# The second layer's gate and up products by seven block products in place of eight

### Which function is being tuned?

```python
def swiglu(h, w_gu, w_dn):
    g, u = jnp.split(h @ w_gu, 2, axis=-1)
    return (jax.nn.silu(g) * u) @ w_dn
...
x = post_norm(x, g2 * swiglu(modulate(x, sh2, sc2), w_gate_up[layer], w_down[layer]),
              ln2_w[layer], ln2_b[layer])
```

### Which lines change?

In the second layer, chunks 3 to 10 of the first half and all 11 of the second (19 chunks) are made from blocks of 128 outputs (gate, up) by 512 channels by 256 tokens. Seven products of sums of blocks take the place of eight products of blocks. VectorE makes four sums of weight blocks for each chunk (128x512 each, from SBUF into SBUF, one of them in place in `stage`), and five additions on PSUM results (128x256). Sums of activations are made once, in `t_sums`, and split by `t_highs` and `t_lows`. For these chunks ScalarE makes the seven high parts and POOL the seven low parts. A chunk then takes seven ring slots in place of four, and 84 matmuls of 256 columns.

```diff
+FIRST_FAST = {(DEPTH - 1, 0): 3, (DEPTH - 1, 1): 0}
+STEPS = 7
+BY_DVE = ()
...
+            def fast_low(l, u, g, i):
+
+                pool.wait_ge(ring_used, g - 7)
+                pool.wait_ge(sem("fast_hi"), slots_of((ACT_HIGH, DVE_LOW), g))
+                nc.gpsimd.tensor_tensor(ring_lo[:, g % RING, :], fast_left(u, i), ring_hi[:, g % RING, :].bitcast(F32),
+                                        ALU.subtract).then_inc(w_ready, 1)
...
+                def fast_chunk(g, f):
+
+                    c = fast_number(l, fh, f)
+                    if f >= 2:
+                        need(pe, "hid_ready", l, f0 + f - 1)
+                    elif f == 1:
+                        need(pe, "dn_read", l, 2 * len(tiles_of(l)))
+                    for i, (gu, r) in enumerate(((0, 0), (1, 0), (1, 1), (0, 1), (0, 0), (1, 0), (0, 1))):
+                        slot_wait(pe, g + i)
+                        if c == 0 and i in T_DONE:
+                            need(pe, "t_done", l, T_DONE[i])
+                        if i == 4:
+                            need(pe, "fast_copy", l, c + 1)
+                        elif i > 4:
+                            need(pe, "fast_read", l, 3 * c + i - 3)
+                        b_hi, b_lo = fast_right(i)
+                        for k in range(4):
+                            w = slice(k * P, (k + 1) * P)
+                            mm = joined(fast_bank(l, fh, f, gu, r), ring_hi[:, (g + i) % RING, w], ring_lo[:, (g + i) % RING, w],
+                                        b_hi[:, k, :], b_lo[:, k, :], i < 4 and k == 0, k == 3)
+                        mm.then_inc(ring_used, 1)
...
+            def fast_highs(l, fh, f):
+
+                g, u = gu_slot(l, fh, f), UNIT0[(l, f"gu{fh}")] + f
+                c = fast_number(l, fh, f)
+                unit_wait(act, u)
+                for i in range(STEPS):
+                    act.wait_ge(ring_used, g + i - 7)
+                    if i in SUM_STEP:
+                        need(act, "fast_sum", l, 4 * c + SUM_STEP[i])
+                    a.activation(ring_hi[:, (g + i) % RING, :], fast_left(u, i), ACT.Copy).then_inc(sem("fast_hi"), 1)
+                    if i == 0 and f and is_fast(l, fh, f - 1):
+                        fast_copy(l, fh, f - 1)
...
+                if (l, fh) == (DEPTH - 1, 0):
+                    t_highs(l)
                 for f in range(HALF):
+                    if f < HALF - 1 and is_fast(l, fh, f + 1):
+                        fast_highs(l, fh, f + 1)
...
+            def t_sums():
+
+                k0, k1 = slice(0, 512), slice(512, D)
+                for j in range(2):
+                    done(v.tensor_tensor(h_more[j][:, k1], h_more[j][:, k1], h_more[j][:, k0], ALU.subtract), "t_ready")
+                for j in range(2):
+                    done(v.tensor_tensor(h_more[j][:, k0], h_more[j][:, k0], hbuf[:, j, k0], ALU.subtract), "t_ready")
+                for j in range(2):
+                    ins = v.tensor_tensor(hbuf[:, j, k0], hbuf[:, j, k0], h_more[j][:, k1], ALU.add)
+                done(ins, "t_ready")
+                done(v.tensor_tensor(hbuf[:, :, k1], hbuf[:, :, k1], hbuf[:, :, k0], ALU.subtract), "t_ready")
...
+            def fast_sum(l, fh, f, n):
...
+                if n == 0:
+                    ins = v.tensor_tensor(s1, a21, a22, ALU.add)
+                elif n == 1:
+                    ins = v.tensor_tensor(a21, a11, a21, ALU.subtract)
+                elif n == 2:
+                    ins = v.tensor_tensor(s2, s1, a11, ALU.subtract)
+                else:
+                    ins = v.tensor_tensor(s4, a12, s2, ALU.subtract)
+                done(ins, "fast_sum")
...
+            def fast_half(l, fh, f, between):
...
+                if more:
+                    fast_sum(l, fh, f + 1, 0)
+                    fast_sum(l, fh, f + 1, 1)
+                after(2)
+                need(dve, "fast_copy", l, c + 1)
+                done(v.tensor_tensor(both[:, :], one[:, :], u2, ALU.add), "fast_read")
+                done(v.tensor_tensor(one[:, :], both[:, :], u1, ALU.add), "fast_read")
+                if more:
+                    fast_sum(l, fh, f + 1, 2)
+                after(3)
+                done(v.tensor_tensor(u2, one[:, :], g2, ALU.add), "fast_read")
+                if more:
+                    fast_sum(l, fh, f + 1, 3)
+                    fast_lows(l, fh, f + 1)
+                between()
+                after(5)
+                link(v.tensor_tensor(u1, both[:, :], u1, ALU.add))
+                after(6)
+                done(v.tensor_tensor(g2, both[:, :], g2, ALU.add), "fast_gate")
...
             def up_half(l, fh):
...
+                if (l, fh) == (DEPTH - 1, 0):
+                    t_sums()
                 for f in range(HALF):
+                    if is_fast(l, fh, f):
+                        fast_half(l, fh, f, first_slices if f == HALF - 1 else lambda: ffn_terms((l, fh), f))
+                        need(dve, "silu_ready", l, fh * HALF + f + 1)
+                        chunk(f)
+                        continue
```

More of the change, by code:

```diff
@@ L47, with is_fast, fast_number @@
 START_TILES = [2, 3, 0, 4, 1, 5]
-def segment(key):
-    return [-4] * 2 + [4] * 7 if key == (1, "win") else SEGMENTS[key[1]]
+FIRST_FAST = {(DEPTH - 1, 0): 3, (DEPTH - 1, 1): 0}
+STEPS = 7
+BY_DVE = ()
+def is_fast(l, fh, f):
+    return f >= FIRST_FAST.get((l, fh), HALF)
+def fast_number(l, fh, f):
+    return sum(is_fast(l, h, j) for h in range(2) for j in range(HALF) if (h, j) < (fh, f))
+def segment(key):
+    if key == (1, "win"):
+        return [-4] * 2 + [4] * 7
+    if key[1][:2] == "gu":
+        return [STEPS if is_fast(key[0], int(key[1][2]), f) else 4 for f in range(HALF)]
+    return SEGMENTS[key[1]]
 def plan():
-    order = []
+    order, kinds = [], []
     for l in range(DEPTH):
@@ L69, in plan @@
             slots += max(n, 0)
+            kinds += [DVE_LOW if j in BY_DVE else ACT_HIGH for j in range(n)] if n == STEPS else [POOL_ALL] * max(n, 0)
             mods += n == 0
@@ L73, in plan, with slots_of, gu_slot @@
             units.append((key, n, own if n < 0 else slots, mods, sent[len(units) % 2]))
-    return order, unit0, slot0, units
-ORDER, UNIT0, SLOT0, UNITS = plan()
+    return order, unit0, slot0, units, kinds
+POOL_ALL, ACT_HIGH, DVE_LOW = range(3)
+ORDER, UNIT0, SLOT0, UNITS, SLOT_KINDS = plan()
+def slots_of(kinds, g):
+    return sum(k in kinds for k in SLOT_KINDS[:g + 1])
+def gu_slot(l, fh, f):
+    return SLOT0[(l, f"gu{fh}")] + sum(segment((l, f"gu{fh}"))[:f])
 FFN_MODS = {(0, 0): [(1, "modA", 0), (0, "modC", 0), (1, "modA", 1), (0, "modC", 1)],
@@ L227, in build @@
         bc = place("bc", [P, 4, D], offset=BR)
+        h_more = [place("h_more0", [P, D], offset=PR + 56320), place("h_more1", [P, D], offset=BR + 4096)]
+        t1_sets = place("t1_sets", [P, 2, 4, 256], R32, offset=X_AT)
+        t4_sets = place("t4_sets", [P, HALF, TOK], R32, offset=PR)
+        w_sum = [place("w_sum0", [P, 512], offset=BR + 4096), place("w_sum1", [P, 512], offset=BR + 6144),
+                 place("w_sum2", [P, 512], offset=PR + 58368)]
+        both = place("both", [P, 256], offset=PR + 8 * TOK * 4)
+        one = place("one", [P, 256], offset=PR + 9 * TOK * 4)
         mod_stage = place("mod_stage", [P, 2, 2, 512], offset=PR + 39936)
@@ L330, in unit_release_wait @@
             elif n:
-                e.wait_ge(w_ready, slots)
+                e.wait_ge(w_ready, slots_of((POOL_ALL, ACT_HIGH), slots - 1))
             else:
@@ L386, in gate_banks @@
         def gate_banks(l, fh, f):
-            parts = len(token_parts(l))
+            parts = 2 if is_fast(l, fh, f) else len(token_parts(l))
             if f % 2:
@@ L399, in gate_acc, with fast_bank, fast_left, fast_right @@
                 return ps[:, f * n_parts:(f + 1) * n_parts, gu * 256:gu * 256 + 256]
-            return ps[:, gate_banks(l, fh, f)[gu], 0:384 if l < DEPTH - 1 else 512]
+            return ps[:, gate_banks(l, fh, f)[gu], 0:256 if is_fast(l, fh, f) else 384 if l < DEPTH - 1 else 512]
+        def fast_bank(l, fh, f, gu, r):
+            return ps[:, gate_banks(l, fh, f)[gu].start + r, 0:256]
+        def fast_left(u, i):
+            block = {0: 0, 1: 2, 4: 1, 5: 3}
+            if i in block:
+                return stage[:, u % 2, block[i] * 512:(block[i] + 1) * 512]
+            return w_sum[{3: 0, 2: 1, 6: 2}[i]][:, :]
+        def fast_right(i):
+            first, second = slice(CTX, CTX + 256), slice(CTX + 256, TOK)
+            return {0: (act_hi[:, 0:4, first], act_lo[:, 0:4, first]),
+                    1: (act_hi[:, 0:4, 0:256], act_lo[:, 0:4, 0:256]),
+                    2: (act_hi[:, 4:8, 0:256], act_lo[:, 4:8, 0:256]),
+                    3: (t1_sets[:, 0, :, :], t1_sets[:, 1, :, :]),
+                    4: (act_hi[:, 4:8, first], act_lo[:, 4:8, first]),
+                    5: (t4_sets[:, 0:4, 0:256], t4_sets[:, 4:8, 0:256]),
```

(120 more changed lines are left out.)

39 lines of the change are left out of this document (25 added, 14 removed).

### What does the profiler show before the change?

One profiled execution on the slowest core, in us unless ns is written; L12 is line 12 of the kernel. 1 busy time (PEld: TensorE's weight loads), 2 busy tenths in 40 slices (PEclk: granted clock), 3 DMA queues, 4 the chain that ended last, 5 costly groups with the idle time before them and its releaser, 6 DMA issues.

```text
span 1629.1 us, 23301 instructions
## 1 busy us (share of the span) xinstructions
PE 1592.0 (98%) x9335; PEld 1358.5 (83%) x9335; DVE 783.9 (48%) x1201; ACT 427.1 (26%) x920; POOL 855.8 (53%) x850
## 2 busy tenths in 40 slices
PE   7999999999999999999999999999999999999997
PEld 5788666778999988899999888886778888888886
DVE  4352265549663414443555396715659322520038
ACT  5512365425400011100002065216534200200011
POOL 4643044633464444544445455613485777777772
PEclk9999999999999999999999999999999999999999
DMA  9312143121453312244561121210032642233321
GB/s 343 118 52 78 41 149 118 57 78 52 119 165 92 117 40 78 67 146 124 177 210 60 66 78 53 78 52 9 15 85 74 195 142 91 90 95 101 104 91 52
DMA packets 161369, 160.89 MB, mean 99 GB/s; under 512 B 6520, under 2 KB 120296, under 8 KB 161264
## 3 DMA queue, kind: packets, MB, share of 16 engines
q1 hardware_dynamic: 140928, 121.40, 24.5%
q10 hardware_dynamic: 20336, 38.03, 7.2%
HBM read 157.31 MB, written 2.10 MB: 98 GB/s over the span
## 4 chain that ended last, share of the span: by engine, by line
PE 86%; DVE 7%; ACT 4%; issue 2%; DMA 1%; SPq 0%; DVEq 0%; POOL 0%; ACTq 0%
PE ps L843 24%; PE ps L845 24%; PE ps L844 24%; PE ps L1123 3%; PE ps L1147 2%; PE ps L1171 2%; ACT probs L1845 1%; DVE resid L2271 1%; DVE act_lo L2184 1%; DVE st L2212 1%; DVE ps L2193 1%; ACT hbuf L1647 1%; PE ps L966 1%; ACT probs_more L1845 1%; PE ps L927 1%
## 5 line engine op out<-in xcount | busy, mean ns | idle before, releaser
L757 POOL TENSOR_SCALAR ring_hi<-stage 128x512 fp32r<-128x512 f32 x352 | 245.3, 697 | 519.5 <-PE ps L845 450.0
L760 POOL TENSOR_TENSOR ring_lo<-stage,ring_hi 128x512 fp32r<-128x512 f32 x352 | 480.8, 1366 | 29.4
L843 PE MATMUL ps<-act_hi,ring_hi 128*128 128x384 f32 (+2 forms) x1088 | 379.1, 348 | 0.5 <-POOL ring_lo L760 0.5
L845 PE MATMUL ps<-act_hi,ring_lo 128*128 128x384 f32 (+2 forms) x1088 | 377.8, 347 | 0.0
L844 PE MATMUL ps<-act_lo,ring_hi 128*128 128x384 f32 (+2 forms) x1088 | 377.8, 347 | 0.0
L843 PE MATMUL ps<-ring_hi,act_hi 128*128 128x512 f32 (+1 forms) x711 | 280.6, 395 | 0.4 <-DVE act_lo L2184 0.4
L845 PE MATMUL ps<-ring_hi,act_lo 128*128 128x512 f32 (+1 forms) x711 | 273.5, 385 | 0.0
L844 PE MATMUL ps<-ring_lo,act_hi 128*128 128x512 f32 (+1 forms) x711 | 273.1, 384 | 0.0
L843 PEld LDWEIGHTS ps<-act_hi,ring_hi 128*128 128x128 f32 x1088 | 204.6, 188 | 13.9 <-POOL ring_lo L760 0.7
L845 PEld LDWEIGHTS ps<-act_hi,ring_lo 128*128 128x128 f32 x1088 | 204.5, 188 | 13.2
L844 PEld LDWEIGHTS ps<-act_lo,ring_hi 128*128 128x128 f32 x1088 | 204.6, 188 | 13.0
(11 more groups left out here) (278 smaller groups left out, 2046.1 us busy)
## 6 DMA issues: line engine op xcount, KB each, us to landing
stage<-in_w_gate_up_dram SPq DMA_DIRECT2D x88, 512.0 KB, 5.1
mod_stage<-in_w_mod_dram ACTq DMA_DIRECT2D x56, 512.0 KB, 4.2
stage<-in_w_in_dram SPq DMA_DIRECT2D x18, 1024.0 KB, 5.0
stage<-in_w_down_dram SPq DMA_DIRECT2D x16, 1024.0 KB, 5.0
stage<-in_w_mod_dram SPq DMA_DIRECT2D x12, 1024.0 KB, 5.2
start_mod<-in_w_mod_dram SPq DMA_DIRECT2D x16, 512.0 KB, 9.7
stage<-in_w_down_dram SPq DMA_DIRECT2D x8, 768.0 KB, 4.4
stage<-in_w_out_dram SPq DMA_DIRECT2D x16, 256.0 KB, 4.5
```

Source lines behind the costliest of these rows:

```text
L757: nc.gpsimd.tensor_scalar(hi_, stage[:, par, j * 512:(j + 1) * 512], 1.0, 0.0, ALU.mult, ALU.add).then_inc(w_hi, 1)
L760: nc.gpsimd.tensor_tensor(lo_, stage[:, par, j * 512:(j + 1) * 512], hi_.bitcast(F32), ALU.subtract).then_inc(w_ready, 1)
L843: nc.tensor.matmul(o, a_hi, b_hi, start=first, stop=False)
L845: return nc.tensor.matmul(o, a_lo, b_hi, start=False, stop=last)
```

### How fast was the old version?

| | before |
|---|---|
| time of the runs, median | 1629.88 us |
| span of the profiled execution | 1629.1 us |
| PE busy | 1592.0 us (98%) |
| PEld busy (weight loads, beside PE) | 1358.5 us (83%) |
| DVE busy | 783.9 us (48%) |
| ACT busy | 427.1 us (26%) |
| POOL busy | 855.8 us (53%) |
| POOL making high parts (L757), x352 | 245.3 us, 697 ns each |
| POOL making low parts (L760), x352 | 480.8 us, 1366 ns each |
| DVE products into `hid` (L2679), x44 | 36.1 us, 821 ns each |
| granted TensorE clock, 40 slices | 9 tenths or more in each |

### What was predicted before the run?

TensorE bounded the kernel before, and POOL was expected to become the limit. Second half -2, first half +3 and activation sums +3 gave +4 us, so 1634 us, range 1617 to 1650 us.

### What happened to the run time?

Run time went up by 1.2%.

The changed kernel takes 1649.83 us in the median of four runs (1648.81 to 1652.18) against 1630.36 for the kernel before beside it: a ratio of 1.0122, with a 95% interval of 1.0108 to 1.0136. That is 19.5 us slower. I had predicted 1634 us and a loss of 4.

A forecast was written before the change was run, and what follows sets the result against it.

The forecast's parts named there:

- TensorE's own price: TensorE per chunk: 10.9 us falls to 10.1 us; if it stayed the limit, 19 chunks would give back 15 us.
- The turns: VectorE operations with both inputs in SBUF alternate with POOL's; four sums hold POOL up about 2 us per chunk.
- the first half's term: Second layer's first half, eight chunks limited by POOL: 8 x 11.1 + 5 - 4 = 90 us against 87.
- VectorE's chain: Per chunk, four sums of up to 1.8 us, five short additions and the product into hid: nearly 11 us.
- The lead in the ring: POOL's lead of about 4 us beyond its next slot pays for the first chunks of each half.
- The second half: Eleven chunks limited by POOL: 11 x 11.1 - 4 = 118 us against 120, about 2 us gained.
- The start: First half's start: seven activation sums at about 1.5 us before chunk 0's SiLU hold chunk 2 back some 3 us.

### Why was the prediction wrong?

**The main cause.** The change is 19.5 us slower because VectorE takes longer than TensorE for those chunks of the first half beside which it also makes the modulation terms (two products of the next modulation weights per chunk, chunks 3 to 7), and because much of its time is waiting for turns: an operation of VectorE with both inputs in SBUF and one of POOL go one after the other. With POOL's low parts cut to 16 columns, and VectorE's work whole, the kernel took 1622.4 us against 1649.8, VectorE's sum of two weight blocks took 0.69 us in place of up to 1.84, and a chunk took 10.08 us, which is TensorE's own pace. With them whole, chunks 5 and 6 took 13.2 us each, of which 5.0 us were VectorE's waiting for turns (by the time that the same operations took with POOL's low parts cut), and TensorE waited 20.8 us in this stage, where it had waited 0.8. POOL itself was not the limit there: it waited 15.3 us from 1300 to 1370 us for high parts that ScalarE could make only after VectorE's sums or after TensorE's release of a slot.

The Trainium skill, in "SBUF — State Buffer", section "SBUF: two separate sides", says that VectorE and GpSimd share one pair of SBUF ports, held for a whole instruction, and that a VectorE operation with two SBUF inputs takes it against a GpSimd operation that reads SBUF while the loser fully blocks. By that rule the trace nearly agrees: a sum that started 0.01 us behind an operation of POOL ended 0.55 us behind it, a little less than the 0.69 us that it takes alone, and additions with one input in PSUM kept their 0.43 us beside a busy POOL.

**TensorE's own price was right.** I had predicted 1634 us, a loss of 4. For TensorE I took three matmuls of 512 columns at 0.68 us and three of 256 at 0.36 us, so 10.9 us per chunk falls to 10.1, and not by an eighth. Measured were 10.88 and 10.08. The most that 19 chunks could win is therefore 15 us. With POOL's low parts cut to 16 columns the kernel won 8; the wait and the dip of the clock at the start of the first half, told below, stood in that run too. The measured 1649.8 us lie just inside my range of 1617 to 1650, but that is luck: no term of my sum had VectorE as the limit.

**The turns were right, but charged to the wrong engine in the first half.** The step that failed is the first half's term, which I set at +3 us (90 us for the eight chunks in place of 87) with POOL's low parts as its limit: the modulation terms on VectorE entered only as 5 us of delay to POOL. Measured were 103.6 us, from the first matmul of chunk 3 to the first of the down product: +16.5 us. I had put VectorE's chain at about 11 us per chunk, without the modulation terms. With them it is 0.69 for the product into `hid`, 1.84 + 1.65 + 1.75 + 0.69 for the four sums, 3.38 for the two terms, 5 x 0.43 for the PSUM additions and 0.73 for the SiLU, in all 12.9 us and 0.3 us of gaps: 13.2. Chunk 7 took 14.9, with VectorE's addition of the bias (1.66 us) on top. Cutting the terms to 16 columns brought chunks 5 and 6 to 10.6 us and the kernel to 1637.1; about 1.8 us of that gain is a dip of the clock that this run's profile did not have.

**The lead in the ring could not pay for it.** POOL can run ahead of TensorE by the eight slots of its ring, and I had let about 4 us of this lead pay for the first chunks of each half. That holds for work that goes through the ring: in the second half the first three steps took 10.08 us before the pace fell to 10.57. It doesn't hold for the copy and the additions on the results of a chunk, which TensorE itself needs for its fifth to seventh product of the same chunk; there 16.9 of the 20.8 us of waiting lie, from the first seven-product chunk on.

**The second half was nearly right.** I expected a gain of 2 us with POOL as the limit at 11.1 us per chunk. POOL was the limit, busy for 10.60 of 10.60 us, at 10.57, since its seven operations lose less to the turns than four times 0.5 us. The half won 3.8 us, and the down products and norms around it lost 2.0, which my sum did not have. Of these, 1.4 us lie ahead of the half's first SiLU, and TensorE waited 1.4 us there for VectorE's additions; no run shows what makes the other 0.6.

**The start was under-priced.** I put 3 us on the sums of activations ahead of the first SiLU. In the changed kernel the first matmul of chunk 3 comes 4.3 us later than before, counted from the first of the stage. With seven products in the second half alone, where those sums still stand at the start of the first, the first half ended 5.1 us late. There the wait ahead of chunk 2 was 2.2 us, where I had put 3; 0.8 us were a second wait for VectorE, ahead of chunk 3; and 2.0 us went with the granted clock, which was 0.79 and 0.64 in the two stretches of 3 us behind the first wait, and so at its lower level, 1.2 GHz, for part of them. The Trainium skill, in "TensorE: Matmul & The Clock Gate", Part 1 on the clock gate, says that an idle TensorE is throttled to half rate; that bears on the dip here. The traces agree in part: behind the same wait of 2.2 us the clock fell in four of the five profiled executions that have it and stayed at 1.00 in the fifth, the one with the modulation terms cut, and behind a wait of 3.09 us at 1304.50 us in the changed kernel it stayed at 1.00 too. The changed kernel has another dip, to 0.50 from 1361 to 1364 us, behind a wait of 2.08 us. It seems to have cost nothing: VectorE did not wait for TensorE in that chunk, and the 1.67 us that it took beyond the chunk before are the bias addition's 1.66.

**Moving the terms.** With the terms behind the product into `hid` the kernel took 1649.5 us, the same as the changed one. So moving this one piece of VectorE's work did not help: TensorE waited less for VectorE's additions, and 2.9 us more for ScalarE's copy, since ScalarE sat behind VectorE's moved terms. Other orders were not tried.

What stays open is how the 27 us between the changed kernel and the one with short low parts divide between VectorE's waits and POOL's own time. Of them 21.3 us lie in the first half, where POOL had pauses; the rest lie in the second half and around it, where POOL is full. No run separated the two.

### What carries over to other kernels?

When work is moved to save TensorE time, add up the whole chain of each helper engine per step, with everything it already does there, and price each VectorE operation with two SBUF inputs at its own time plus what is left of POOL's operation if POOL is busy without a pause. Buffers ahead of TensorE hide a slow producer for a while; they hide nothing of work on a product's result that the next product waits for. And halving the columns of a matmul takes it from 0.227 to 0.120 us here, so an eighth less arithmetic took only 7% off TensorE's time for a chunk.

### What did the runs show of the hardware?

What a VectorE operation loses by waiting for a busy POOL is nearly the same at any width: 16 columns took 0.23 us alone and 1.2 us beside POOL, and 512 columns 0.69 and 1.65 to 1.84, so about 1.0 to 1.15 us were added in either case. A VectorE operation with one SBUF input and a scalar (`bc<-mod_stage,c_silu`) took turns too: 1.15 us for 16 columns beside POOL and 0.23 alone. POOL lost 0.45 us where it waited for a sum (1.73 against 1.28), and 0.51 in the kernel before (1.81 against 1.30). TensorE's granted clock fell behind an idle time of 2.2 us in four of five profiled executions, and in the fifth it did not.
